# One 128-column product for two heads in place of two 64-column products, in the attention values of a fused two-layer kernel

### What is the reference?

```python
# layer 1: each of 16 rows of 64 queries attends to a window of 8 rows x 64 columns, masked
sc = jnp.einsum('bjqhd,bkjchd->bhjqkc', qb, k_band).astype(jnp.float32) * scale
sc = jnp.where(mask, sc + bias.astype(jnp.float32), -jnp.inf)
p = jax.nn.softmax(sc, axis=(-2, -1)).astype(v.dtype)
o = jnp.einsum('bhjqkc,bkjchd->bjqhd', p, v_band)          # the product of the change
...
# layer 2: causal, three dilations; the kernel computes them as one causal softmax with a bias
p = jnp.exp(scores - lse[..., None])
o = jnp.einsum('bhrnqk,bhrnkd->bhrnqd', p, vw.astype(jnp.float32))   # the product of the change
```

### What does the change do?

In layer 1 the two products of a key tile, 128 keys x 64 queries x 64 features for each head, become one of 128 x 128 queries x 128 features, whose two off-diagonal 64x64 blocks (queries of one head with v of the other) are not used. The VectorE multiply, which wrote 128 partitions from one 64-column range, becomes two of 64 partitions, one for each diagonal block. In layer 2 the two products, which split the 128 queries into halves, become one with all 128 queries and the 128 features of a pair of heads, of which the multiply reads the 64 of its head. The number of matmuls falls from 544 to 272 and from 576 to 288.

```diff
@@ layer 1, values
             for j in range(tiles):
-                for i in range(2):
-                    h = 2 * p + i
-                    last = nc.tensor.matmul(ps[i * HD:(i + 1) * HD, 6 + u % 2, 0:HD],
-                                            prob_t[:, u % 2, j * P + i * HD:j * P + (i + 1) * HD],
-                                            v[:, t0 + j, h * HD:(h + 1) * HD], start=(j == 0), stop=(j == tiles - 1))
+                last = nc.tensor.matmul(ps[:, 6 + u % 2, 0:P], prob_t[:, u % 2, j * P:(j + 1) * P],
+                                        v[:, t0 + j, p * P:(p + 1) * P], start=(j == 0), stop=(j == tiles - 1))
@@ layer 1, store
-            nc.vector.tensor_scalar(out[:, p % 2, r, :], ps[:, 6 + u % 2, 0:HD], stat[:, 2, u:u + 1],
-                                    None, ALU.mult).then_inc(out_stored, 2)
+            for i in range(2):
+                half = slice(i * HD, (i + 1) * HD)
+                nc.vector.tensor_scalar(out[half, p % 2, r, :], ps[half, 6 + u % 2, half],
+                                        stat[half, 2, u:u + 1], None, ALU.mult).then_inc(out_stored, 1)
@@ layer 2, values
+            pair = h // 2
             for j in range(blocks(u)):
-                for q in range(2):
-                    last = nc.tensor.matmul(ps[q * HD:(q + 1) * HD, 6 + u % 2, 0:HD],
-                                            prob_t[:, u % 3, j * P + q * HD:j * P + (q + 1) * HD],
-                                            v[:, j, h * HD:(h + 1) * HD], start=(j == 0), stop=(j == blocks(u) - 1))
+                last = nc.tensor.matmul(ps[:, 6 + u % 2, 0:P], prob_t[:, u % 3, j * P:(j + 1) * P],
+                                        v[:, j, pair * P:(pair + 1) * P], start=(j == 0), stop=(j == blocks(u) - 1))
@@ layer 2, store
-            nc.vector.tensor_scalar(g.att_tok[:, i, h * HD:(h + 1) * HD], ps[:, 6 + u % 2, 0:HD], stat[:, 2, u:u + 1],
+            mine = slice((h % 2) * HD, (h % 2) * HD + HD)
+            nc.vector.tensor_scalar(g.att_tok[:, i, h * HD:(h + 1) * HD], ps[:, 6 + u % 2, mine], stat[:, 2, u:u + 1],
                                     None, ALU.mult).then_inc(out_stored, 1)
```

### Where does the old version spend its time?

One profiled execution on the slowest core, in us unless ns is written; L12 is line 12 of the kernel. 1 busy time (PEld: TensorE's weight loads), 2 busy tenths in 40 slices (PEclk: granted clock), 3 DMA queues, 4 the chain that ended last, 5 costly groups with the idle time before them and its releaser, 6 DMA issues.

```text
span 1598.5 us, 28848 instructions
## 1 busy us (share of the span) xinstructions
PE 1527.9 (96%) x11618; PEld 1337.5 (84%) x11618; DVE 852.4 (53%) x1535; ACT 632.2 (40%) x1265; POOL 447.0 (28%) x507
## 2 busy tenths in 40 slices
PE   6999999969999799999999999999989998999998
PEld 6999789958878577777899998888979997888887
DVE  5239410078888588744412562534336776788532
ACT  5321011157777466533322123322344443766300
POOL 0212221110000176523012122221147885333430
PEclk9999999989999999999999999999989999999999
DMA  8313112100000222275305335522010020211332
GB/s 239 55 53 106 53 37 89 58 5 1 1 1 1 79 55 55 61 186 175 87 1 65 68 85 83 65 42 49 27 57 14 15 74 1 94 55 55 121 119 79
DMA packets 80107, 102.48 MB, mean 64 GB/s; under 512 B 21023, under 2 KB 64191, under 8 KB 79976
## 3 DMA queue, kind: packets, MB, share of 16 engines
q1 hardware_dynamic: 79976, 100.64, 24.5%
HBM read 77.48 MB, written 23.12 MB: 63 GB/s over the span
## 4 chain that ended last, share of the span: by engine, by line
PE 51%; DMA 3%; ACT 2%; DVE 2%; issue 1%; POOL 0%; SPq 0%; ACTq 0%; DVEq 0%
PE s_ps L362 21%; PE s_ps L1162 9%; PE s_ps L2589 2%; PE s_ps L1961 2%; PE s_ps L1974 2%; DMA qT<-s_gate 2%; PE s_ps L2575 2%; PE s_ps L2564 2%; PE s_ps L988 1%; PE s_ps L2565 1%; PE s_ps L2010 1%; PE s_ps L2023 1%; PE s_ps L969 1%; PE s_ps L2552 1%; DMA p_w_raw<-w_in 1%
## 5 line engine op out<-in xcount | busy, mean ns | idle before, releaser
L328 POOL TENSOR_TENSOR p_w_lo<-p_w_raw,p_w_hi 128x2048 fp32r<-128x2048 f32 (+1 forms) x27 | 126.3, 4676 | 544.8 <-ACT p_w_hi L312 544.8
L362 PE MATMUL s_ps<-p_w_hi,w_out_hi 128*128 128x256 f32 (+1 forms) x640 | 182.0, 284 | 0.4 <-ACT p_spill L387 0.3
L362 PE MATMUL s_ps<-p_w_hi,w_out_lo 128*128 128x256 f32 (+1 forms) x640 | 179.7, 281 | 0.0
L362 PE MATMUL s_ps<-p_w_lo,w_out_hi 128*128 128x256 f32 (+1 forms) x640 | 179.6, 281 | 0.0
L362 PE MATMUL p_ps<-p_w_hi,hT_hi 128*128 128x256 f32 x576 | 163.7, 284 | 3.0 <-DVE p_w_lo L322 3.0
L362 PE MATMUL p_ps<-p_w_hi,hT_lo 128*128 128x256 f32 x576 | 162.9, 283 | 0.0
L362 PE MATMUL p_ps<-p_w_lo,hT_hi 128*128 128x256 f32 x576 | 162.9, 283 | 0.0
L362 PEld LDWEIGHTS s_ps<-p_w_hi,w_out_hi 128*128 128x128 f32 x640 | 120.5, 188 | 1.4 <-ACT p_spill L387 0.8
L362 PEld LDWEIGHTS s_ps<-p_w_lo,w_out_hi 128*128 128x128 f32 x640 | 120.8, 189 | 0.0
L362 PEld LDWEIGHTS s_ps<-p_w_hi,w_out_lo 128*128 128x128 f32 x640 | 120.6, 188 | 0.0
L312 ACT CAST p_w_hi<-p_w_raw 128x2048 fp32r<-128x2048 f32 (+1 forms) x28 | 53.4, 1908 | 160.6 <-DMA p_w_raw<-w_in 82.3
(11 more groups left out here) (295 smaller groups left out, 3807.4 us busy)
## 6 DMA issues: line engine op xcount, KB each, us to landing
p_w_raw<-w_in SPq DMA_DIRECT2D x27, 1024.0 KB, 8.7
s_gate<-p_spill SPq DMA_DIRECT2D x48, 128.0 KB, 1.8
kbT<-x SPq DMA_DIRECT2D x8, 512.0 KB, 7.3
b_w_raw<-w_out SPq DMA_DIRECT2D x8, 512.0 KB, 5.5
qT<-s_gate SPq DMA_DIRECT2D x8, 512.0 KB, 6.2
qT<-x SPq DMA_DIRECT2D x8, 512.0 KB, 3.8
s_x<-qT SPq DMA_DIRECT2D x8, 512.0 KB, 3.8
c_table<-s_line SPq DMA_DIRECT2D x8, 512.0 KB, 3.5
```

Source lines behind the costliest of these rows:

```text
L328: ops.tensor_tensor(self.w_lo[:, c % 2, :, 0:w], self.raw[:, :, 0:w], self.w_hi[:, c % 2, :, 0:w].bitcast(F32), ALU.subtract).then_inc(sel ...
L362: last = self.nc.tensor.matmul(out, lhs, rhs, start=(kt == 0 and i == 0), stop=(kt == KT - 1 and i == 2))
```

### How long did it take before?

| | us |
|---|---|
| median of three runs (lowest, highest) | 1601.8 (1600.26, 1603.56) |
| profiled execution: its own time | 1600.26 |
| its span in the trace | 1598.5 |
| TensorE busy over the span | 1527.9 (96%) |
| VectorE, ScalarE, GpSimd busy | 852.4, 632.2, 447.0 |
| neighbourhood attention, first to last `values` | 558.6 to 681.7 |
| causal attention, first to last `values` | 1364.4 to 1498.7 |
| VectorE multiply of the result, each layer (64 of them, 128x64) | 284 ns each |
| TensorE waiting, 560 to 682 us | 0.9 in total |

### Did it help?

New time over old: 1.0134, so slower.

The kernel with the change took 1624.88 us (median of four, 1622.13 to 1628.65) against 1602.68 before (four runs, 1600.26 to 1609.21): ratio 1.0134, 95% interval 1.0095 to 1.0173. It is slower, by 22 us and not by 50. The profiled execution has a span of 1617.8 us against 1598.5.

The account below looks back on a forecast made before the run. TensorE was taken to bound both attentions. Layer 1's values products went from 41 to 65 us (+24) and layer 2's from 43 to 69 (+26), about +50 in all: 1652 us, between 1637 and 1662.

Parts of the forecast that it names:

- The main cause: Values products, both layers: two 64-column products run side by side, the wide one gives this up; about +50 us in all.
- The rival: Values products: 30 ns is a rate per column, wide instructions take 60 ns, time about 1598 us; chance of faster 0.03.
- the price of a narrow group: Values groups before, both layers: 30 ns an instruction plus about 0.13 us a group; 0.61 us for 16, 0.73 for 20.
- the price of a wide instruction: Values products after: about 0.12 us each, group overhead included; 65 us in layer 1, 69 us in layer 2.
- VectorE's second multiply moves nothing: Layer 1: at most 0.28 us a unit, staying under TensorE's some 2.3 us a unit, so no time added.
- The likeliest case: Whole kernel: slower, at 1652 us, about +50 us; chance of slower 0.94.
- small waits: Both attentions: where small waits are now absorbed, the loss is a few us smaller.
- columns that nobody reads: Wide values products: giving up side-by-side running to compute unread blocks; twice the columns cost four times as much an instruction.

### Why the direction and the main cause were right and the size was wrong

The change replaced pairs of float32 products with 64-wide weights by single products with 128-wide weights, and the time rose by 22 us (ratio 1.0134, 1.0095 to 1.0173). The prediction said 1652 us, 50 slower.

**The main cause, as predicted.** The two narrow products of a key tile ran side by side in the two halves of the array's columns, and the wide product gives that up. A narrow instruction took 30 ns in turn with its neighbour in the other half. With the loops exchanged, so that neighbours lie in the same half, the same instructions took 57 ns and the kernel was 40 us slower (ratio 1.0251, 1.0236 to 1.0266). A tile cost 0.12 us in four narrow instructions and costs 0.22 in two wide ones; over 560 tiles that is 56 us of loss. Against it stands what the wide form saves, about 34 us: each of the 128 groups of narrow instructions cost 0.25 to 0.28 us beside its instructions, half of it inside the group and half at its neighbours. The rest is the 22 us measured; two smaller terms, about 4 us less for the wide groups of layer 2 and 3.5 more for VectorE, cancel. The rival, that 30 ns was a plain rate per column and that nothing would be lost, is refuted. The exchange also puts neighbours on the same half of the output; four wide products with separate outputs took 0.90 to 0.96 us in another stage and four that add to one output 0.89 here, which speaks against a price of adding, but no run separates it for narrow weights. The Trainium skill, "TensorE: Matmul & The Clock Gate", section "Part 3: Packing small matmuls — row/col tiling", says that matmuls in different tiles of the array run concurrently, and the exchanged loops show it here. The same section says in its list that a weight load overlaps running matmuls only where the row group differs, and ahead of that list it names a background weight buffer as another case. These pairs use all 128 rows and differ in columns alone, and each instruction, its load of 64 weights included, still takes 30 ns in place of 57. So a different row group is not needed, and here the measurement decides; whether a background buffer is what serves, no run shows.

**The step that failed first: the price of a narrow group.** The prediction took it as its piece of the chain, 0.61 us for 16 instructions: 30 ns each and 0.13 us for the group. The piece leaves out what the neighbours pay. The start of the narrow group came 0.33 us after the last 512-column product, against 0.23 for a wide group, and the transposes behind it took 0.41 us instead of 0.36. That is 0.15 us a unit in layer 1. In layer 2 four transposes ahead of a narrow group took 0.53 us instead of 0.44 and the first product behind it 0.34 instead of 0.31, 0.12 together. Over 64 units each, about 17 us that the wide form saves were missing from the sum. With the narrow group of each unit of layer 1 cut in two, the same work with one more visit to narrow weights, the kernel took 19.4 us more than before (ratio 1.0128, 1.0111 to 1.0145) and layer 1 20.6 more, so a whole visit costs about 0.3 us beside its instructions.

**The second: the price of a wide instruction.** The prediction took 0.12 us from groups of four independent products in another stage, of eight instructions each, which start 0.96 and 0.90 us apart; only the slower of the two gives 0.12, the other 0.11. In the new groups it is 0.11: ten cost 1.11 us and eight 0.89 in layer 1, sixteen 1.79 and fourteen 1.56 in layer 2. Counted from start to start, layer 1 spent 48 x 0.89 + 16 x 1.12 = 61 us on them, not 65, and layer 2 about 59, not 69 (a group of 14 takes 1.48 us, one of 2 takes 0.14, so 0.11 an instruction less 0.07 a group). That is about 14 us.

**The third: "VectorE's second multiply moves nothing".** It compared VectorE's mean work with TensorE's longer unit. VectorE rose to 37.15 of 40 us in layer 1, and its splits of output weights, about 1.2 us each, fall on single units; in such a unit TensorE's group started 0.64 us after the last product ahead of it instead of 0.23. With a single multiply, which leaves out the results of every second head, and the same work on TensorE, layer 1 took 132.1 us instead of 135.6. The step was 3.5 us too low.

The sum put right: 50 predicted, less 17, less 14, plus 3.5 is 22 to 23, and 22 was measured. It is not as exact as that: by layer it gives 14 and 8 us where the two stretches grew by 12.5 and 8.9, so the errors partly cancel. The likeliest case lay so far off because the price of a narrow group came from rows that show only its inside, and the range allowed only for small waits, not for a term missing 128 times.

**A reading that fell on the way.** The prediction put the wide form's price down to columns that nobody reads. With wide weights and only the 64 columns that are read, in layer 2 alone and with layer 1 as changed, layer 2 took 144.6 us, no less than the 143.2 of the wide product, and the kernel had ratio 1.0144 (1.0127 to 1.016) to before. With narrow weights and 128 columns layer 2 took 160.6 us, against 134.3 with 64, and the kernel had ratio 1.0157 (1.0137 to 1.0177). One account fits the five forms: in its part of the array a float32 instruction takes about 0.11 us for 128 weights or 128 columns and 0.055 for 64, whichever is longer, and two halves run at once.

| weights, columns, order | us for one instruction |
|---|---|
| 64, 64, halves in turn | 0.030 |
| 64, 64, same half | 0.057 |
| 64, 128, halves in turn | 0.054 |
| 128, 64 | 0.11 |
| 128, 128 | 0.11 |

The second and fourth rows multiply the same 64 columns and differ in the width of the weights, so the width sets the price there, 0.057 against 0.11. That it does so through the time of the load, and not because the instruction takes the whole array, is inferred from the load that each instruction carries; no run separates the two. What makes the passage to narrow weights and back cost 0.12 to 0.15 us outside the group stays open. The traces of layer 1 show when: the first load of a wide group starts 0.23 us ahead of its multiplication, while the product before it still runs, and the first load of a narrow group starts with its multiplication, after 0.36 us without a load.

### What carries over to other kernels?

Where float32 weights change with every product, halves of the array's columns used in turn doubled the rate, and neither fewer instructions nor fewer columns made up for their loss; keep the order of the loops that alternates the halves. Each visit to the narrow form has a fixed price, here 0.25 to 0.32 us in all, against 0.10 us saved a tile, so it pays for groups of several tiles. In layer 2 a group of three tiles took 0.50 us narrow, with 0.12 more at its neighbours, and 0.59 wide; one of four took 0.62 and 0.12 narrow, and 0.81 wide. So the narrow form paid from four tiles on, and by an estimate from these groups (one tile: 0.27 and 0.12 narrow, 0.14 wide; two: 0.38 and 0.12, 0.37; eight units of each length) a kernel that takes the wide form for the shorter ones alone would be about 3 us faster than the one before; it was not run. Take the price of a group from the start of the last instruction ahead of it to the start of the one after its neighbour, not from its own piece, and check a less busy engine unit by unit where it has work that comes only now and then.

### What did the runs show of the hardware that was not expected?

- Float32 products with 128-wide weights took 0.11 us each with 64 columns as with 128.
- Going from 128-wide to 64-wide weights and back cost 0.12 to 0.15 us outside the group; a second visit in each unit cost 0.32 us (20.6 us over 64 units).
- A wide group's first weight load started 0.23 us ahead of its multiplication, a narrow group's first load only with it.
- With one half of the array after the other instead of in turn, 16 narrow instructions took 0.90 us, all of it theirs at 57 ns; in turn they took 0.61, of which 0.13 were beside their 30 ns each.
